# The last two groups of a down projection in one bank, column blocks of whole tiles, and a second norm by single tiles

### What does this kernel compute?

```python
def layer_norm(x, g, b):
    xf = x.astype(jnp.float32)
    mu = xf.mean(-1, keepdims=True)
    var = jnp.square(xf - mu).mean(-1, keepdims=True)
    return ((xf - mu) * lax.rsqrt(var + LN_EPS) * g + b)

def block_output(x, h_m, h_a, w_out, ln1_g, ln1_b, w_gate, w_up, w_down, ln2_g, ln2_b):
    mix = jnp.concatenate([h_m, h_a], axis=-1)
    x = layer_norm(ALPHA * x + mix @ w_out, ln1_g, ln1_b)
    ff = (jax.nn.silu(x @ w_gate) * (x @ w_up)) @ w_down
    return layer_norm(ALPHA * x + ff, ln2_g, ln2_b)
```

### What was edited?

Group 9's down projection no longer stands between the two slices of group 10. The split down weights of group 10 get a region of their own (`wds_last`, over the first gate weights), and the last two groups are multiplied together: 12 matmuls into one bank for each output slice and column block, then one add. The column blocks of this joint product are 384, 384 and 288 tokens, which are whole tiles. The norm's batches are tiles 0 to 2, 3 to 5, then 6, 7 and 8 one by one. VectorE's statistics of one tile stand behind the adds of slices 2, 3 and 4 of the next block, root and shift behind slices 4 and 5, the gain of one tile behind each of slices 5, 6 and 7. The transposes of a finished block stand behind slice 1 instead of 2. VectorE adds the bias of the last tile alone. The normed tiles, gain and bias lie in other regions.

```diff
--- before.py
+++ after.py
@@ -1317,7 +1317,7 @@
         gain_col, bias_col = put("gain_columns", ST0 + 152, KD), put("bias_columns", ST0 + 160, KD)
 
         x_tm = [put(f"x_tm{i}", XT0 + i * D if i < 4 else GS1 + (i - 4) * D, D) for i in range(TILES)]
-        y_tm = [put(f"y_tm{i}", GS0 + i * D if i < LAST else GS1, D) for i in range(TILES)]
+        y_tm = [put(f"y_tm{i}", GS1 + i * D if i < 4 else GR0 + (i - 4) * D if i < LAST else SILU0, D) for i in range(TILES)]
         wdraw = put("down_weight", WD0, 2 * D).rearrange("p (k n) -> p k n", k=2)
         wo = [put(f"out_weight_split{h}", at, 2 * KD * 512, F32R).rearrange("p (k s n) -> p k s n", k=KD, s=2)
               for h, at in enumerate((W0, W1))]
@@ -1325,7 +1325,8 @@
                   for h, at in enumerate((W0, W1))]
         mix0 = put("mix_split", gates_at, 2 * KD * P, F32R).rearrange("p (s k n) -> p s k n", s=2, k=KD)
 
-        gain, bias_ = (put(f"norm_{n}", HS0 + 4 * T + r * D, D) for r, n in enumerate(("gain", "bias")))
+        wds_last = put("weight_split_last", GS0, 4 * KD * P, F32R).rearrange("p (s k n) -> p s k n", s=2, k=2)
+        gain, bias_ = (put(f"norm_{n}", XS0 + r * D, D) for r, n in enumerate(("gain", "bias")))
         wds = ws.rearrange("p (s k n) -> p s k n", s=2, k=2)
         norms = {}
         for name in ("first", "second"):
@@ -1584,20 +1585,23 @@
             sp.wait_ge(wd_lo, GROUPS)
             sp.dma_start(wdraw, wd[:, 2 * (GROUPS - 1):2 * GROUPS, :]).then_inc(wd_in, 16)
 
-        def pe_down(pe, g, s, n, d, c):
+        def thirds(c):
+            return slice(c * CH, (c + 1) * CH)
+
+        def pe_down(pe, g, s, n, d, cols):
 
             pe.wait_ge(d_added, g * (3 * MD) + (n + 1))
             for k in range(2):
                 for a, b in PARTS:
-                    mm = pe.matmul(PS[6 + n % 2][:, 0:CH], wds[:, a, k, d * P:(d + 1) * P],
-                                   hs[:, 2 * s + k, b, c * CH:(c + 1) * CH],
+                    mm = pe.matmul(PS[6 + n % 2][:, 0:cols.stop - cols.start], wds[:, a, k, d * P:(d + 1) * P],
+                                   hs[:, 2 * s + k, b, cols],
                                    start=(k == 0 and (a, b) == PARTS[0]), stop=(k == 1 and (a, b) == PARTS[-1]))
             mm.then_inc(d_ps, 1)
 
-        def dve_add(dve, g, n, d, c):
-            y = y_acc[:, d, c * CH:(c + 1) * CH]
+        def dve_add(dve, g, n, d, cols):
+            y = y_acc[:, d, cols]
             dve.wait_ge(d_ps, g * (3 * MD) + (3 * MD + n + 1))
-            dve.tensor_tensor(y, y, PS[6 + n % 2][:, 0:CH], ALU.add).then_inc(d_added, 1)
+            dve.tensor_tensor(y, y, PS[6 + n % 2][:, 0:cols.stop - cols.start], ALU.add).then_inc(d_added, 1)
 
         def pe_ffn(pe):
             def gate(g, u, first=False):
@@ -1625,12 +1629,16 @@
                 pe.wait_ge(h_lo2, g * 6 + 6)
                 for d in range(MD):
                     for c in range(3):
-                        pe_down(pe, g, s, 3 * d + c, d, c)
+                        pe_down(pe, g, s, 3 * d + c, d, thirds(c))
 
             def body(g, s):
                 gate(g, 0)
                 down(g - 1, 1 - s)
                 gate(g, 1)
+
+            def last_gates():
+                gate(GROUPS - 1, 0)
+                gate(GROUPS - 1, 1)
 
             gate(0, 0, True)
             gate(0, 1)
@@ -1638,7 +1646,7 @@
                 body(j * 2 + 1, 1)
                 body(j * 2 + 2, 0)
             body(GROUPS - 2, 1)
-            body(GROUPS - 1, 0)
+            last_gates()
 
         def high(act, g, u):
 
@@ -1660,12 +1668,20 @@
                 act.wait_ge(d_ps, g * (3 * MD) + 3 * MD)
                 act.activation(wds[:, 0], wdraw, ACT.Copy).then_inc(wd_hi, 1)
 
+            def high_down_last(g):
+
+                act.wait_ge(wd_in, g * 16 + 16)
+                act.wait_ge(gu_ps, 6 * GROUPS + 3)
+                act.activation(wds_last[:, 0], wdraw, ACT.Copy).then_inc(wd_hi, 1)
+
             def body(g, last=False):
                 high(act, g, 1)
                 gates_(g, 0)
                 if not last:
                     high(act, g + 1, 0)
-                high_down(g)
+                    high_down(g)
+                else:
+                    high_down_last(g)
                 gates_(g, 1)
 
             with act.Fori(0, GROUPS - 1) as g:
@@ -1694,7 +1710,7 @@
                         .then_inc(h_lo2, 1)
 
             def add(g, n):
-                dve_add(dve, g, n, n // 3, n % 3)
+                dve_add(dve, g, n, n // 3, thirds(n % 3))
 
             def body(g, s):
                 hide(g, 0, s, range(2))
@@ -1711,7 +1727,8 @@
                 body(j * 2 + 1, 1)
                 body(j * 2 + 2, 0)
             body(GROUPS - 2, 1)
-            body(GROUPS - 1, 0)
+            hide(GROUPS - 1, 0, 0)
+            hide(GROUPS - 1, 1, 0)
 
         def pool_ffn(pool):
 
@@ -1719,9 +1736,9 @@
                 pool.wait_ge(g_hi, g * 2 + (u + 1))
                 pool.tensor_tensor(gs[u][:, 1], graw, gs[u][:, 0].bitcast(F32), ALU.subtract).then_inc(g_lo, 1)
 
-            def low_down(g):
+            def low_down(g, w=wds):
                 pool.wait_ge(wd_hi, g + 1)
-                pool.tensor_tensor(wds[:, 1], wdraw, wds[:, 0].bitcast(F32), ALU.subtract).then_inc(wd_lo, 1)
+                pool.tensor_tensor(w[:, 1], wdraw, w[:, 0].bitcast(F32), ALU.subtract).then_inc(wd_lo, 1)
 
             pool.sem_inc(wd_lo, 1)
             low(0, 0)
@@ -1731,15 +1748,15 @@
                 low(g + 1, 0)
                 low_down(g)
             low(GROUPS - 1, 1)
-            low_down(GROUPS - 1)
-
-
-
-        DONE = [(c + 1) * CH // P for c in range(2)] + [TILES]
-        BATCHES = [range(DONE[c - 1] if c else 0, DONE[c]) for c in range(3)]
-        LAST_GROUP = GROUPS - 1
-
-        BY_DVE = range(TILES - 2, TILES)
+            low_down(GROUPS - 1, wds_last)
+
+
+
+        ENDS = [slice(0, 3 * P), slice(3 * P, 6 * P), slice(6 * P, T)]
+        BATCHES = [range(0, 3), range(3, 6)] + [range(i, i + 1) for i in range(6, TILES)]
+        LAST_GROUP = GROUPS - 2
+
+        BY_DVE = range(TILES - 1, TILES)
         dve_normed = sem("dve_normed")
 
         def pe_y(pe):
@@ -1747,10 +1764,21 @@
             pe.wait_ge(wd_lo, GROUPS + 1)
             pe.wait_ge(h_lo2, 6 * GROUPS)
 
-            def turn(c):
+            def down_both(n, d, cols):
+
+                pe.wait_ge(d_added, LAST_GROUP * (3 * MD) + (n + 1))
+                for w, s in ((wds, 1), (wds_last, 0)):
+                    for k in range(2):
+                        for a, b in PARTS:
+                            mm = pe.matmul(PS[6 + n % 2][:, 0:cols.stop - cols.start], w[:, a, k, d * P:(d + 1) * P],
+                                           hs[:, 2 * s + k, b, cols], start=(s == 1 and k == 0 and (a, b) == PARTS[0]),
+                                           stop=(s == 0 and k == 1 and (a, b) == PARTS[-1]))
+                mm.then_inc(d_ps, 1)
+
+            def turn(tiles, c):
 
                 pe.wait_ge(d_added, 3 * MD * LAST_GROUP + (2 + MD * (c + 1)))
-                for n in range(2 * BATCHES[c].start, 2 * BATCHES[c].stop):
+                for n in range(2 * tiles.start, 2 * tiles.stop):
                     i, g = divmod(n, 2)
                     if n >= 4:
                         pe.wait_ge(nm["nput"], n - 3)
@@ -1760,47 +1788,58 @@
 
             for c in range(3):
                 for d in range(MD):
-                    pe_down(pe, LAST_GROUP, 0, MD * c + d, d, c)
-                    if d == 2 and c:
-                        turn(c - 1)
-            turn(2)
+                    down_both(MD * c + d, d, ENDS[c])
+                    if d == 1 and c:
+                        turn(BATCHES[c - 1], c - 1)
+            turn(range(6, TILES), 2)
 
         def act_y(act):
             nm = norms["second"]
 
-            def centre(tiles):
-
+            def put_turned(tiles):
+                for n in range(2 * tiles.start, 2 * tiles.stop):
+                    i, g = divmod(n, 2)
+                    act.wait_ge(nm["nT"], n + 1)
+                    act.activation(y_tm[i][0:rows(i), 512 * g:512 * g + 512], PS[n % 4][0:rows(i), :], ACT.Copy)\
+                        .then_inc(nm["nput"], 1)
+
+            def centre(c):
+
+                tiles = BATCHES[c]
+                act.wait_ge(nm["var_in"], c + 1)
+                t = slice(tiles.start, tiles.stop)
+                act.activation(rstd[:, t], rstd[:, t], ACT.Sqrt).then_inc(nm["std"], 1)
                 act.wait_ge(nm["shift"], tiles.stop)
                 for i in tiles:
                     r = rows(i)
                     act.activation(y_tm[i][0:r, :], y_tm[i][0:r, :], ACT.Identity, bias=moments[0:r, i, 0:1],
                                    scale=rstd[0:r, i:i + 1]).then_inc(nm["centred"], 1)
 
-            for c in range(3):
-                for n in range(2 * BATCHES[c].start, 2 * BATCHES[c].stop):
-                    i, g = divmod(n, 2)
```

(74 more changed lines are left out.)

### What did one profiled run look like?

The page is one execution under the profiler, slowest core; times in us unless marked ns, Lnnn a source line. Parts: engine busy times, 40 slices in busy tenths (PEclk is TensorE's granted clock), DMA queues, the critical chain, the costliest instruction groups (busy, mean ns, idle before and its releaser), DMA issues.

```text
span 1717.4 us, 27522 instructions
## 1 busy us (share of the span) xinstructions
PE 1613.3 (94%) x10804; PEld 1483.5 (86%) x10804; DVE 778.1 (45%) x1682; ACT 467.3 (27%) x948; POOL 412.6 (24%) x388
## 2 busy tenths in 40 slices
PE   6989999999999995979999999999999999999983
PEld 6955999999996664558779999999999999999983
DVE  2046899999205662255365223133232331322337
ACT  3365222211225562126144211111112112121013
POOL 3530444212210000105277221122221122222004
PEclk9979999999999998899999999999999999999997
DMA  5200212232317105113311211111111111110002
GB/s 173 57 26 0 86 41 66 63 98 94 99 47 240 26 26 173 50 37 118 126 50 47 69 33 50 51 50 50 50 29 46 51 50 50 50 45 30 25 1 101
DMA packets 116781, 110.38 MB, mean 64 GB/s; under 512 B 15906, under 2 KB 101542, under 8 KB 116658
## 3 DMA queue, kind: packets, MB, share of 16 engines
q1 hardware_dynamic: 116658, 108.61, 20.4%
HBM read 88.61 MB, written 19.95 MB: 63 GB/s over the span
## 4 chain that ended last, share of the span: by engine, by line
PE 51%; DVE 2%; issue 1%; ACT 0%; DVEq 0%
PE bank L1614 30%; PE bank L1592 15%; PE bank L1395 6%; DVE y_tm L1826 1%; DVE stats L1801 1%; PE bank L1535 0%; DVE y_tm L1829 0%; PE bank L1758 0%; DVE y_acc L1600 0%; ACT y_tm L1776 0%; PE bank L992 0%; PE bank L1023 0%; DVE moments L1807 0%; DVE hidden L1685 0%; ACT silu L1655 0%
## 5 line engine op out<-in xcount | busy, mean ns | idle before, releaser
L1614 PE MATMUL bank<-x_split,gate_up_split 128*128 128x352 f32 x3168 | 510.9, 323 | 3.5 <-DVE hidden L1685 2.5
L1614 PEld LDWEIGHTS bank<-x_split,gate_up_split 128*128 128x128 f32 x3168 | 507.4, 188 | 4.4 <-DVE hidden L1685 3.1
L2067 PE MATMUL bank<-w_split,xT_split 128*128 128x256 f32 (+1 forms) x2160 | 268.9, 283 | 7.3 <-POOL w_split L2273 7.3
L1592 PE MATMUL bank<-hidden_split,weight_split 128*128 128x352 f32 x1584 | 259.3, 324 | 9.8 <-DVE y_acc L1600 7.7
L2067 PEld LDWEIGHTS bank<-w_split,xT_split 128*128 128x128 f32 (+1 forms) x2160 | 257.0, 180 | 10.5 <-issue 8.2
L1592 PEld LDWEIGHTS bank<-hidden_split,weight_split 128*128 128x128 f32 x1584 | 256.1, 189 | 11.0 <-DVE y_acc L1600 8.6
L1685 DVE TENSOR_TENSOR hidden<-silu,bank 128x352 f32<-128x352 f32 x66 | 34.4, 521 | 413.2 <-ACT silu L1655 413.1
L1720 POOL TENSOR_TENSOR gate_up_split<-gate_up,gate_up_split 128x2048 fp32r<-128x2048 f32 x22 | 104.3, 4740 | 377.4 <-ACT gate_up_split L1647 377.4
L1600 DVE TENSOR_TENSOR y_acc<-y_acc,bank 128x352 f32<-128x352 f32 x264 | 137.3, 521 | 110.4 <-PE bank L1592 109.1
L2362 DVE TENSOR_SCALAR_CACHE_REDUCE chosen<-scores,level 128x384 uint8<-128x384 f32 (+2 forms) x198 | 174.3, 943 | 1.2
L2126 PE MATMUL bank<-xT_split,w_split 128*128 128x352 f32 x864 | 138.5, 323 | 0.0
(11 more groups left out here) (254 smaller groups left out, 1643.1 us busy)
## 6 DMA issues: line engine op xcount, KB each, us to landing
w_unit<-in_w_in_dram SPq DMA_DIRECT2D x16, 1024.0 KB, 5.6
gate_up<-in_w_gate_dram SPq DMA_DIRECT2D x22, 512.0 KB, 4.0
gate_up<-in_w_up_dram SPq DMA_DIRECT2D x22, 512.0 KB, 5.3
down_weight<-in_w_down_dram SPq DMA_DIRECT2D x11, 1024.0 KB, 5.4
scratch_dram<-feature_stage SPq DMA_DIRECT2D x36, 176.0 KB, 1.8
scores<-in_x_prompt_dram SPq DMA_DIRECT2D x8, 512.0 KB, 5.2
out_dram<-stage SPq DMA_DIRECT2D x32, 128.0 KB, 1.7
out_weight<-in_w_out_dram SPq DMA_DIRECT2D x16, 256.0 KB, 6.4
```

The costliest lines, as they stand in the source:

```text
L1592: mm = pe.matmul(PS[6 + n % 2][:, 0:CH], wds[:, a, k, d * P:(d + 1) * P], hs[:, 2 * s + k, b, c * CH:(c + 1) * CH], start=(k == 0 and (a, ...
L1614: mm = pe.matmul(PS[2 * c + w][:, 0:CH], gs[u][:, a, w, k, :], xs[:, b, k, c * CH:(c + 1) * CH], start=(k == 0 and (a, b) == PARTS[0]), st ...
L2067: mm = pe.matmul(bank[0:rows(i), 0:HALF], xs1[:, a, k, tile_cols(i)], w[:, b, k, :], start=(k == 0 and (a, b) == PARTS[0]), stop=(k == KD ...
```

### How long did it take before?

| | |
|---|---|
| median of 3 runs | 1720.71 us (1719.81 to 1722.46) |
| the profiled execution | 1719.58 us, its span 1717.4 us |
| mean granted clock of TensorE | 0.974 |
| busy: PE, PEld | 1613.3 us (94%), 1483.5 us (86%) |
| busy: VectorE (DVE) | 778.1 us (45%) |
| busy: ScalarE (ACT), GpSimd (POOL) | 467.3 us (27%), 412.6 us (24%) |
| line 1614 (gate and up), PE busy | 510.9 us, 3168 matmuls |
| line 1592 (down), PE busy | 259.3 us, 1584 matmuls |

### Faster or slower?

New time over old: 0.9958, so close to no change.

The changed kernel takes 1712.82 us (median of 5 runs, 1712.09 to 1714.42) against 1720.71 us before: ratio 0.9958, 95% interval 0.9947 to 0.9969. It is faster by 7.9 us where 13 us were forecast, and lies just above the range given. The profiled execution took 1713.44 us, its span is 1711.6 us, 5.8 us shorter than before.

The account below looks back on a forecast made before the run. TensorE was taken to bound the kernel up to 1649 us, VectorE from there, with TensorE waiting on two banks. Gains of 8.8 us before the last product and about 4 us behind it made 13 us: 1707.7 us, range 1704 to 1712.5.

Parts of the forecast that it names:

- the direction: Whole kernel: faster by over 0.2% with chance 0.94, within 0.2% with 0.03, slower with 0.03.
- the front's mechanism: Up to the last down product: 12 matmuls per bank before one add leave room for one tile's statistics; 8.8 us earlier.
- Start of the joint product: After group 10's gates: TensorE starts the last two groups' products at about 1628.4 us, the 2.1 us wait staying.
- The stretch up to the last product: Transposes 5.2 us, products 46.2 us, leftover waits about 1.4 us: last product ends near 1681.2 us, 8.8 us earlier.
- The tail behind the last product: From the last down product to the end: shrinks from 27.4 to about 23 us, a gain of 4 us.
- the size of a gain: VectorE's norm gains between adds in the last column blocks: 1.76 us each.
- 1.4 us of waits put down for TensorE: Inside the joint product: leftover waits of about 1.4 us where gains slowed by GpSimd stand between adds.
- the last add: End of the joint product: the last adds come about 3 us later behind gains.
- the handling of the last three tiles one by one: Norm's tail: three tiles flowing one by one, counted as part of the tail's gain of 4 us.
- The way named to the other side: Last two column blocks: gains and statistics stop TensorE 12 times by 1.2 to 2 us, giving 1725 us; slower had 0.03.

### Why the forecast had the direction and the front's mechanism right, and the size wrong

**The main cause of the gain.** The last two groups in one bank give TensorE 12 matmuls (2.09 us for 384 columns, 1.6 us for 288) between adds, and one tile's statistics (1.28 us) fit in between. Neither half does it alone: with the joint product alone and the norm in batches the kernel took 1718.8 us, the same as before (ratio 0.9996, interval 0.9985 to 1.0007), with TensorE stopped three times for 7.1 us; with the norm by tiles and units of 6 matmuls it took 1724.1 us, slower than before (1.002, interval 1.001 to 1.003). Together they took 1712.8 us. The stretch from the end of group 10's first gates to the end shrank by 6.4 us; the halves alone gave -3.1 and +3.7 us, so by these traces 7 us exist only with both. Cutting the gains as well is no part of the cause: with the three gains of a batch in a row again, statistics still cut, the way up to the last product took 79.5 us against 80.7 us, and 86.8 us before. What keeps those gains hidden is the change's small third part, the transposes one unit earlier: TensorE has two units and 24 transposes to do beside the gains and stops for 0.8 us, where with one unit more in front of the transposes it stopped for 2.6 us.

**Start of the joint product: right.** The forecast moved group 9's products behind the gates and put this start at 1628.4 us; it was seen at 1629.02 us, with the 2.1 us wait for the last hidden values as before.

**The stretch up to the last product: right in kind, too large.** Forecast to end at 1681.2 us, 8.8 us early; it ended at 1684.6 us, 5.4 us early. Of the 3.4 us missing, 0.6 us arose before the change acts; 1.6 us was TensorE's clock, granted at 0.66 from 1629 to 1634 us, by which its first ten units took 22.73 us, where they took 21.17 us with all bias on VectorE and 21.18 us with the last three tiles in a batch; 0.3 us was a longer wait for adds (1.7 us, where 1.4 us had been put). About 0.9 us is in smaller pieces whose cause stays open.

**The tail behind the last product: this step failed.** It was forecast to shrink from 27.4 to about 23 us and was 27.0 us. Up to the end of the gains it grew from 6.1 to 7.9 us, and from there to the end it shrank from 21.3 to 19.1 us only. Two terms were wrong.

The first is the size of a gain. The sum used the mean of the kernel before, 1.76 us, and, but for 1.4 us of waits put down for TensorE, counted gains set between adds at no other price. But that mean belongs to gains in a row, of which only one in three is held up. The rows of VectorE and GpSimd in the kernel before (start us, us):

```profile
1690.46 5.66 DVE L1826 TENSOR_TENSOR y_tm<-y_tm,norm_gain 128x1024 f32<-128x1024 f32 x3
...
1691.75 8.86 POOL L1846 TENSOR_TENSOR y_tm<-y_tm,norm_bias 128x1024 f32<-128x1024 f32 x3 [11.57 <-DVE y_tm L1826]
```

VectorE's gain has both inputs in SBUF, as has GpSimd's bias, and the one that starts second waits for the whole of the other: a gain alone took 1.23 us, a gain that started 0.2 us behind a bias 3.22 us. In a row VectorE starts its second gain first, so GpSimd waits, and only the third gain waits for GpSimd; with an add in between, which reads a bank, GpSimd gets in first both times. So the change itself turned three gains of 5.7 us into 7.6 and 7.7 us in the two blocks. That pushed the last add to 4.8 us behind the last product, where about 3 us had been counted, and put tile 5's gain behind it with 3.2 us. The Trainium skill's page "SBUF — State Buffer", section "Who interferes with whom", says that "A DVE instruction with two SBUF inputs contends with a GpSimd instruction that reads SBUF" (DVE is VectorE) and that "Issue order, not op shape, decides who blocks." This case's traces agree: 2.0 us more for each gain that came second to a bias, 0.45 us as usual for an add with one input in a bank, and 1.28 us as usual for a tile's statistics beside a bias. Two runs show that the collision is the price: with the gains put back together the stretch to the end fell by 2.1 us in the traces (1710.9 us against 1712.8 us, with overlapping intervals), and with all bias additions given to VectorE, 9.8 us of additional work for it, the kernel took 1712.2 us, no more than 1712.8 us. With the bias left out altogether it took 1701.2 us, but that run takes out work and collision at once.

The second is the handling of the last three tiles one by one, forecast as part of the 4 us of gain. It is a loss. With the gains together, the way from the end of the gains to the end took 20.1 us with the tiles one by one and 17.1 us with the three as a batch; in the changed kernel it took 19.1 us, so there the loss is rather 2 us than 3. The kernel with the batch took 1709.2 us, the fastest of the complete variants, though its interval of 0.9921 to 0.9954 overlaps that of the one-by-one version, 0.9925 to 0.9958. What does shorten the tail is that the last block leaves three tiles, one of them of 32 rows, where it left four: both variants with a batch of three had a tail of 23.1 us. That the forecast had about 23 us for the one-by-one tail is chance. One by one gave this back: VectorE waits 1.8 us for ScalarE, which centres tile 6 before it copies tile 8 out of its banks, and GpSimd's additions now fall between VectorE's small steps, where one of 0.16 us took 1.98 us.

**The way named to the other side** (TensorE stopped at nearly every bank of the last two column blocks, 12 times, 1725 us) did not happen with the joint product. Something like it happened without it, with the norm by tiles and units of 6 matmuls: eight stops, 8.1 us in all, and 1724.1 us; that the two times are so close is chance.

What stays open: the difference of 7.9 us between the medians against 5.8 us between the two traces lies within the interval (5.3 to 9.1 us), and why the clock fell at the start of the joint product in some kernels and not in others was not settled.

### What carries over to other kernels?

A producer with two banks hides only a unit or two of the adding engine's other work: here lengthening the unit and cutting the statistics smaller were one change, and either half alone brought nothing or harm. A piece too long for that can stand where the producer has other work to do, as the gains did beside the transposes. When VectorE and GpSimd both run operations with inputs in SBUF, price such an operation by who starts first, not by its mean, and keep VectorE's in a row where it is the one that is waited for. Before splitting a short last batch into single pieces, look whether an engine's queue holds a copy behind another piece's later step, as ScalarE's did here; the batch of three was 2 to 3 us shorter.

### What did the runs show of the hardware that I had not expected?

A VectorE operation on one column, 0.16 us when free, took 1.98 us beside a GpSimd addition on 1024 columns that had started 0.4 us before; so even the small bookkeeping of a norm is exposed.

After dense matmuls and the same wait of 2.1 us TensorE's granted clock fell in the first microseconds of the down product in four of the kernels (the changed one, the joint product alone, the one without a bias, the one with the gains together) and stayed full in the other four. The stretches of the changed kernel and of the one with the last three tiles in a batch (busy us and count by engine, granted clock, DMA share, GB/s):

```profile
1629.00:1634.00 5.00, 4.98 (x20) 5.00 (x21) 0.56 (x1) 0.00 (x0) 0.00 (x0) 0.66 0.48 153
1634.00:1649.00 15.00, 15.00 (x88) 15.00 (x87) 3.88 (x7) 0.00 (x0) 0.00 (x0) 1.00 0.00 0
```

```profile
1628.00:1633.00 5.00, 4.65 (x27) 4.68 (x28) 1.01 (x4) 0.00 (x0) 0.00 (x0) 1.00 0.54 188
```

20 matmuls in 4.98 us against 27 in 4.65 us, for 1.6 us in all: a granted clock of 0.66 is part of the time at 1.2 GHz, and 1.00 is 2.4 GHz again. TensorE's instructions and the load of the norm's gain and bias are the same in both stretches (DMA share 0.48 and 0.54), so neither explains it. Each kernel has one trace here; whether the clock differs between executions of one kernel is not shown.
